# Attention stages: the transposes of a step's probabilities placed ahead of the scores of two steps on

## The diff under test

In the loop over steps, `turn_probs(s)` is written before `scores(s + 2)` instead of after it. `scores`, `turn_probs` and `values` themselves, their waits, and the programs of all other engines are the same.

```diff
                 scores(s0)
                 scores(s0 + 1)
                 for s in range(s0, s1):
+                    turn_probs(s)
                     if s + 2 < s1:
                         scores(s + 2)
-                    turn_probs(s)
                     if s > s0:
                         values(s - 1)
                 values(s1 - 1)
```

## The program it belongs to

```python
# A: 8 heads, two maps per head of 64, causal, relative bias
logits = einsum('bqhmd,bkhmd->bhmqk', qb, k) * scale + bias
logits = where(rel >= 0, logits, -inf)
p = softmax(logits, axis=-1)
w = p[:, :, 0] - lam * p[:, :, 1]
o = einsum('bhqk,bkhe->bqhe', w, v)
# B: 16 heads of 64, causal, with a decay
logits = einsum('bqhd,bkhd->bhqk', qb, k) * scale + decay
p = softmax(where(causal, logits, -inf), axis=-1)
o = einsum('bhqk,bkhd->bqhd', p, v)
# X: 4 heads of 256 over 256 memory positions, no mask
```

## Baseline

| what | number |
|---|---|
| median of 3 runs | 2321.94 us (2320.3 to 2325.09) |
| profiled execution, its own time | 2321.63 us |
| profiled execution, span of the trace | 2319.8 us |
| PE, DVE, ACT, POOL busy share of the span | 86%, 69%, 37%, 34% |
| A, 336.24 to 356.00 us (19.76 us): busy PE, DVE, ACT | 14.31, 16.03, 16.65 us |
| A, the same stretch: granted clock | 0.85 of full speed |
| A, starts of three turn_probs in the chain of waits | 338.05, 347.96, 354.49 us |
| B, 942.00 to 975.00 us (33.00 us): busy PE, DVE, ACT | 31.49, 11.25, 15.88 us |
| B, the same stretch: granted clock | 0.59 of full speed |
| B, starts of four turn_probs in the chain of waits | 945.86, 954.16, 962.45, 968.70 us |
| X, 1568.00 to 1585.00 us (17.00 us): busy PE, DVE, ACT | 12.98, 5.53, 7.74 us |

### Profiler output for the unedited kernel

The page is one execution under the profiler, slowest core; times in us unless marked ns, Lnnn a source line. Parts: engine busy times, 40 slices in busy tenths (PEclk is TensorE's granted clock), DMA queues, the critical chain, the costliest instruction groups (busy, mean ns, idle before and its releaser), DMA issues.

```text
span 2319.8 us, 33619 instructions
## 1 busy us (share of the span) xinstructions
PE 2003.3 (86%) x12810; PEld 1685.6 (73%) x12810; DVE 1609.1 (69%) x2833; ACT 854.1 (37%) x1350; POOL 782.1 (34%) x545
## 2 busy tenths in 40 slices
PE   6999997999999999999989979998976667667666
PEld 6999986999989998699989879997932222222222
DVE  6886876886667757343248997654797878787765
ACT  3444444444444444444434325544422121221211
POOL 1444102444214442133430002402265455454451
PEclk7999998999999998599999999999998888888888
DMA  7778851677637775045453334452699999999996
GB/s 307 285 276 338 298 211 65 226 275 275 242 134 284 280 275 199 1 161 182 157 172 145 146 128 170 175 182 91 241 414 422 422 422 421 422 422 422 422 422 264
DMA packets 88439, 602.76 MB, mean 260 GB/s; under 512 B 9876, under 2 KB 11220, under 8 KB 21245
## 3 DMA queue, kind: packets, MB, share of 16 engines
q1 hardware_dynamic: 37276, 243.46, 29.1%
q0 software_dynamic: 37120, 268.52, 27.9%
q10 hardware_dynamic: 13920, 89.15, 10.2%
HBM read 597.86 MB, written 3.16 MB: 259 GB/s over the span
## 4 chain that ended last, share of the span: by engine, by line
PE 59%; DMA 22%; DVE 14%; issue 3%; ACT 2%; ACTq 0%; POOL 0%; DVEq 0%; SPq 0%; POOLq 0%
PE ps L746 43%; DMA row_pair<-in_peer_uv,mod_ring 20%; PE ps L777 6%; PE ps L1097 3%; DVE w_lo L1538 2%; DVE work L1858 2%; DVE row_pair L2045 2%; DVE SQ L1858 2%; PE ps L815 1%; DVE mod_acc L1563 1%; PE ps L905 1%; DMA first_more<-in_ada 1%; DVE work L1603 1%; PE ps L920 1%; DVE root L1593 1%
## 5 line engine op out<-in xcount | busy, mean ns | idle before, releaser
L746 PE MATMUL ps<-HH,w_hi 128*128 128x256 f32 x2208 | 633.8, 287 | 24.6 <-DVE w_lo L1538 23.9
L746 PE MATMUL ps<-HL,w_hi 128*128 128x256 f32 x2208 | 628.8, 285 | 0.0
L746 PE MATMUL ps<-HH,w_lo 128*128 128x256 f32 x2208 | 628.7, 285 | 0.0
L1097 PE MATMUL ps<-row_pair,diag 128*128 128x512 f32 x768 | 430.1, 720 | 194.4 <-ACT diag L1505 194.4
L1538 DVE TENSOR_TENSOR w_lo<-raw,w_hi 128x2048 fp32r<-128x2048 f32 (+1 forms) x188 | 409.9, 2180 | 213.6 <-ACT w_hi L1119 213.2
L1119 ACT ACTIVATE w_hi<-raw 128x2048 fp32r<-128x2048 f32 (+1 forms) x248 | 438.6, 1770 | 304.1 <-PE ps L746 240.3
L1097 PEld LDWEIGHTS ps<-row_pair,diag 128*128 128x128 f32 x768 | 172.1, 232 | 451.8 <-ACT diag L1505 245.3
L746 PEld LDWEIGHTS ps<-HH,w_hi 128*128 128x128 f32 x2208 | 428.1, 194 | 27.9 <-DVE w_lo L1538 26.9
L719 POOL DMA_INDIRECT row_pair<-in_peer_uv,mod_ring x256 | 320.4, 1252 | 334.1 <-PE ps L1097 254.8
L746 PEld LDWEIGHTS ps<-HL,w_hi 128*128 128x128 f32 x2208 | 428.1, 194 | 0.0
L746 PEld LDWEIGHTS ps<-HH,w_lo 128*128 128x128 f32 x2208 | 427.8, 194 | 0.0
(11 more groups left out here) (267 smaller groups left out, 3008.3 us busy)
## 6 DMA issues: line engine op xcount, KB each, us to landing
raw<-in_f_in SPq DMA_DIRECT2D x88, 1024.0 KB, 4.9
mod_ring<-in_ada ACTq DMA_DIRECT2D x74, 1024.0 KB, 6.3
raw<-in_f_out SPq DMA_DIRECT2D x64, 704.0 KB, 5.2
raw<-in_mix_a SPq DMA_DIRECT2D x16, 1024.0 KB, 4.8
raw<-in_mix_g SPq DMA_DIRECT2D x8, 1024.0 KB, 4.9
raw<-in_pq SPq DMA_DIRECT2D x8, 1024.0 KB, 4.8
first<-in_ada ACTq DMA_DIRECT2D x4, 1024.0 KB, 10.9
raw<-in_a_q SPq DMA_DIRECT2D x4, 1024.0 KB, 6.7
```

What stands on the lines that cost most here:

```text
L746: ins = mm(out_, ops[1] if left else ops[0], ops[0] if left else ops[1], start=(first and k == k0 and n == 0), stop=(last and k == k1 - 1 ...
L1097: last = mm(ps[:, 2 * t + c, :], diag[:, d, :], row_v(k)[:, c * 512:(c + 1) * 512], start=False, stop=False)
```

## Expected

It took A to be paced by a loop through VectorE, ScalarE and TensorE, and B by TensorE alone. 2322 + 6 (A) + 6 (B) = 2334 us, plus 1 us for B's clock: 2335 us, range 2328 to 2343.

## Timing with the edit

The edit cost 0.79% of the run time.

| | before | after |
|---|---|---|
| median | 2322.11 us (2320.3 to 2325.09, 4 runs) | 2340.54 us (2339.45 to 2342.15, 4 runs) |
| ratio | | 1.0079, 95% interval 1.0063 to 1.0094 |
| profiled execution, its own time | 2321.63 us | 2339.45 us |
| span of the trace | 2319.8 us | 2337.7 us |
| mean granted clock | 0.919 | 0.910 |

The kernel became 0.8% slower. Of the 17.9 us between the two spans, A holds 45.91 - 37.97 = 7.94 us and B 74.85 - 65.76 = 9.09 us; the work between them takes as long as before, and the rest, 0.9 us, lies ahead of A and behind B.

What follows compares the result with a forecast made beforehand.

Steps and rivals of the forecast that it cites:

- the order of the scores is what matters, and in both stages: Six steps each of A and B: scores(s+2), formerly computed under probs(s), go behind transposes needing probs(s); X stays.
- B's steady gap of 0.8 to 1.1 us a step: B: TensorE, until now without gaps, idles this long each step, with only the values between scores and next transposes.
- B's sum of 6 us: B: TensorE's idle time of 0.8 to 1.1 us a step, over six steps, adds 6 us.
- A's sum of 6 us, 1.1 us in each of six steps: A: VectorE waits about 0.5 us for transposes plus half of 1.29 us of scores each step; 6 us over six.
- Nothing for the rest of A: A outside its six changed steps: the prediction added no time there.
- 1 us for the clock in B: B: more idle on TensorE may keep the clock low for longer; adds 1 us, from 2334 to 2335 us.
- The way to the other side, that earlier transposes raise the clock earlier: B: copies and values fed sooner, clock rises two steps earlier, saving 4 us: 2318 us; faster by over 0.2%: chance 0.03.

## Looking back

### Why the prediction was right, and where its terms were off

The forecast was 2335 us in a range of 2328 to 2343 us, slower with a chance of 0.88; measured were 2340.54 us against 2322.11 us, a ratio of 1.0079. In both stages with a changed order (A, the differential attention, and B, the forgetting attention) the main cause of the loss is that the scores of two steps on now wait behind the transposes of a step's probabilities, which themselves wait for VectorE to make these (`probs`), while VectorE's next piece of work, `logits`, waits for those scores. TensorE and VectorE, which used to overlap, wait for each other in every step.

In B this shows as 7.87 us of TensorE waiting for `probs` where it had worked without a break. The stage grew by 9.09 us, from 65.76 to 74.85 us: 6.99 us more idle time of TensorE and 2.10 us more busy time for the same work at a lower mean clock (0.52 in place of 0.55). A kernel with half of the scores put back ahead of the transposes had no such waits and took 67.45 us there, at the same mean clock of 0.52. In A the chain of waits, which had passed through the exponentials on ScalarE, now goes from the transposes over the scores and VectorE back to the transposes: a step became 4.9 us long at the low clock and 3.8 us at the high one, where three steps had taken 9.91 us, 3.3 us each, and the stage grew from 37.97 to 45.91 us.

Point by point:

- **That the order of the scores is what matters, and in both stages: right.** With the new order in A alone the kernel took 2329.53 us, in B alone 2334.65 us, against 2321.11 us. Stage X (attention to a memory), which issues no scores inside its loop, kept its time: busy TensorE is 12.98 us before and 13.10 us after in 17 us of it.
- **B's steady gap of 0.8 to 1.1 us a step: right.** It was 0.87 us in three steps. In the last it was 0.54 us; that step has no subtraction of key parts on VectorE (0.34 us in the others).
- **B's sum of 6 us, that gap six times: too small.** The step that failed was to take the values (the matmuls with the transposed probabilities, 1.5 us) as cover in all six steps. Ahead of the first two changed transposes there are no values to run, and TensorE waited 2.36 us each time. This term alone is 2 x (2.36 - 0.87) = 3 us more.
- **A's sum of 6 us, 1.1 us in each of six steps: the six steps grew by 5.99 us, but that is luck.** From the first changed transposes to those of the seventh step it took 19.07 us before (335.42 to 354.49) and 25.06 us after (336.11 to 361.17). VectorE did wait 1.07 us for scores, as said, but at the high clock a step grew by only about 0.5 us, from 3.3 to 3.8 us: the old step had waits of VectorE for the exponentials, 0.3 to 0.5 us, which the new one has not. The first two steps, at the low clock in both kernels, grew by 2.3 and 1.6 us to 4.9 us, because the transposes (0.90 instead of 0.55 us) and the scores (1.61 instead of 0.45 us) lie in the loop now. The prediction used one size for both clocks, too large for the one and too small for the other.
- **Nothing for the rest of A: the stage lost 7.94 us, 1.95 us more.** They lie behind the changed steps. The last transposes came 0.68 us later behind those of the seventh step; they wait 0.71 us for `probs` now and did not wait before. From them to the output projection the work is in the same order in both kernels, but ran at the low clock from 359 to 372 us after: it took 11.13 us before and 12.40 us after, and in two other kernels with the old order in A it took 12.26 and 12.40 us as well.
- **1 us for the clock in B: the right direction, too small.** It was the 2.10 us of busy time. The clock rose near 965 us before and near 993 us after, and the last moved block of scores took 3.29 us at the risen clock before and 5.33 us after. The idle time grew by 6.99 us and not by 7.87, because the end of B waits less now: ahead of the transposes of the last two steps 0.54 and 0.41 us, where the last ones waited 1.81 us before.
- **The way to the other side, that earlier transposes raise the clock earlier: did not happen.** The clock rose later.

That the loss in B is nothing but the clock does not hold: at the same low clock a step took 9.23 us, against 8.29 us in the old order, and the kernel with the halved scores was 7.40 us shorter at the same mean clock. Filling TensorE's waits with useless transposes of the identity brought the clock up from 947 us on and B down to 64.03 us. The same transposes in the old order gave 65.24 us there, and no change of the whole (ratio 0.9997): in that order they cost 7.32 us of TensorE's time and the clock gave it back. So a rise of the clock was to be had in either order, and the gain from the filler is no measure of what the clock took.

In A the clock has a larger part. With its waits filled in the same way the stage ran at a mean clock of 0.91 (0.87 before, 0.74 after) and took 42.35 us: of the 7.94 us some 3.6 us came back with the clock, most of it behind the changed steps, and 4.4 us stayed. The six changed steps still took 23.97 us, against 19.07 us before. How the clock would have stood without the change in those very microseconds can't be read from one trace of each kernel; A in its old order took 37.97, 39.30 and 40.05 us in three runs and B 65.76 and 63.14 us in two, in the new order, in kernels that add no work to the stage, A took 45.91, 46.27 and 47.91 us and B 74.85, 74.95 and 74.84 us.

That TensorE did not go around the waiting transposes is also what the Trainium skill says (TensorE: Matmul & The Clock Gate, "Step-by-step: what each phase is for"): matmuls stay in program order, only weight loads are pulled ahead. The trace agrees: at 944.92 us the transposes of B had made TensorE wait 2.36 us, and the next scores started only behind them, at 946.39 us.

### What to carry to other kernels

On an engine that executes in order, put the work whose inputs are ready ahead of the work that waits for another engine, above all where the ready work feeds the engine that is waited for; otherwise the two engines take turns. To size such a change, follow the new loop once around at each clock level that the stage runs at, and look at the first and the last step by themselves: what covers a wait in the steady state may be missing there. When filler work makes a kernel faster, put the same filler into the kernel before as well, ahead of saying what it made good.

### What the runs showed of the hardware

- Work without a break did not bring the clock up here. Before the change TensorE was busy 46.00 of 46 us in B, as the trace counts it, at a granted clock of 0.50, that is 1.2 GHz; with the scores halved it was busy 57.47 of 58 us, and still at 0.50. The Trainium skill (TensorE: Matmul & The Clock Gate, "Why this matters for your kernels") advises to keep TensorE busy without a break to get the full clock; by that advice B would have left the low level early, and in these two runs it did not.
- With transposes of a 128x128 identity added to B, the clock left its low level near 933 us in the old order, 19 us into the stage and with 8 of them done, and near 947 us in the new one, 23 us into it and with 16 of them done. Without them it left it 51 and 34 us into the stage in two runs of the old order, and 71 us into it in the new one. In the old order, and with the added work in either, it then moved between its two levels and did not stay up. What it was about the added work that raised it was not tried.
- The same code in A stood at different levels in different runs. With the new order in A, TensorE stood at the high level from 351 to 358 us in one run and at the low one from 351 to 360 us in another (the one with transposes added in B, which runs later), and A took 45.91 and 47.91 us. The old order took 37.97 to 40.05 us in three runs.
